# Projections of the stick-breaking heads moved into the attention loop, and the output projection of the next token group moved into the FFN's down projection

**Profile.** One profiled execution on the slowest core, in us unless ns is written; L12 is line 12 of the kernel. 1 busy time (PEld: TensorE's weight loads), 2 busy tenths in 40 slices (PEclk: granted clock), 3 DMA queues, 4 the chain that ended last, 5 costly groups with the idle time before them and its releaser, 6 DMA issues.

```text
span 4765.3 us, 54586 instructions; the slowest of 8 cores (4748.8 to 4765.3 us)
## 1 busy us (share of the span) xinstructions
PE 3308.1 (69%) x17670; PEld 1522.5 (32%) x17880; DVE 1507.4 (32%) x2369; ACT 2373.4 (50%) x2922; POOL 300.2 (6%) x424
## 2 busy tenths in 40 slices
PE   1587786886856555755565556655528888998889
PEld 1355454554521111211121112111103344444444
DVE  2634445344453222222222222322251222122221
ACT  4233242332417899588958987789911111121111
POOL 1100101001020000000000000000030000000000
PEclk8656656556567999888998989789958999999999
DMA  5100000000000000000000000000038544665445
GB/s 135 28 8 7 11 1 10 8 6 5 2 7 7 0 1 1 7 1 0 1 7 1 0 1 1 1 0 1 0 64 139 103 98 96 124 110 102 93 102 102
DMA packets 69636, 165.67 MB, mean 35 GB/s; under 512 B 22128, under 2 KB 30448, under 8 KB 69360
## 3 DMA queue, kind: packets, MB, share of 16 engines
q0 software_dynamic: 37552, 106.44, 13.8%
q1 hardware_dynamic: 31808, 55.72, 3.7%
HBM read 251.79 MB, written 16.78 MB: 56 GB/s over the span
## 4 chain that ended last, share of the span: by engine, by line
PE 55%; ACT 18%; issue 12%; DVE 9%; DMA 4%; POOL 1%; ACTq 0%; DVEq 0%; SPq 0%; POOLq 0%
PE pb L187 53%; ACT X L195 12%; PE pb L191 3%; DVE qr L199 1%; DMA xs<-x 1%; ACT rden L195 1%; DMA ring<-wgu 1%; DVE E L199 1%; DVE qn L199 1%; DVE oT L207 1%; ACT E L195 1%; DVE rs L215 1%; DMA Wd<-w_down 1%; DMA x<-x 1%; ACT qkvT L195 1%
## 5 line engine op out<-in xcount | busy, mean ns | idle before, releaser
L187 PE MATMUL pb<-sp,tri 128*128 128x512 bf16 x1064 | 435.5, 412 | 737.5 <-ACT X L195 726.5
L199 DVE TENSOR_TENSOR A<-E,X 128x1024 bf16<-128x1024 bf16 x576 | 399.0, 693 | 1311.0 <-ACT X L195 1311.0
L195 ACT ACTIVATE sp<-E 128x1024 bf16<-128x1024 bf16 x576 | 608.5, 1056 | 192.8 <-DVE E L199 151.3
L187 PE MATMUL pb<-h2T,ring 128*128 128x512 bf16 x2752 | 622.3, 385 | 37.0 <-DMA ring<-wgu 21.9
L187 PE MATMUL pb<-qkvT 64*128 64x128 bf16 (+1 forms) x2688 | 544.2, 372 | 71.3 <-DVE vaug L211 69.4
L195 ACT ACTIVATE E<-pb 128x1024 bf16<-128x1024 f32 x576 | 585.4, 1016 | 16.1 <-PE pb L187 16.1
L195 ACT ACTIVATE X<-pb 128x1024 bf16<-128x1024 f32 x576 | 580.0, 1007 | 7.0 <-PE pb L187 6.1
L187 PE MATMUL pb<-sp,sl 128*128 128x512 bf16 x1088 | 453.2, 417 | 73.6 <-ACT X L195 71.9
L187 PEld LDWEIGHTS pb<-sp,tri 128*128 128x128 bf16 x1152 | 113.8, 101 | 1045.8 <-issue 991.6
L195 ACT ACTIVATE expS<-pb 128x512 bf16<-128x512 f32 x384 | 225.4, 597 | 373.4 <-PE pb L187 318.6
L187 PEld LDWEIGHTS pb<-h2T,ring 128*128 128x128 bf16 x2816 | 276.3, 99 | 381.2 <-issue 72.4
(11 more groups left out here) (76 smaller groups left out, 2830.3 us busy)
## 6 DMA issues: line engine op xcount, KB each, us to landing
ring<-wgu POOLq DMA_DIRECT2D x176, 512.0 KB, 5.8
xs<-x SPq DMA_DIRECT2D x32, 512.0 KB, 6.2
x<-x SPq DMA_DIRECT2D x32, 512.0 KB, 7.1
out<-x SPq DMA_DIRECT2D x32, 512.0 KB, 2.6
Wp<-w_pairs POOLq DMA_DIRECT2D x8, 768.0 KB, 8.9
Wd<-w_down POOLq DMA_DIRECT2D x2, 2816.0 KB, 31.1
ropeb<-rope SPq DMA_DIRECT2D x64, 64.0 KB, 1.9
Wo<-w_out POOLq DMA_DIRECT2D x1, 2048.0 KB, 24.5
```

Source lines behind the costliest of these rows:

```text
L187: return lambda e: e.matmul(out, lhsT=lhsT, rhs=rhs, start=start, stop=stop, **kw)
L195: return lambda e: e.activation(out=out, in_=in_, func=func, **kw)
L199: return lambda e: e.tensor_tensor(out=out, in0=in0, in1=in1, op=op)
```

**Starting point.**

| what | value |
|---|---|
| time, median of 2 runs | 4765.97 us |
| profiled execution, its own time | 4766.88 us |
| its span (slowest core, core 6) | 4765.3 us |
| PE busy | 3308.1 us (69%) |
| ACT busy | 2373.4 us (50%) |
| DVE busy | 1507.4 us (32%) |
| ACT E<-pb, 576 times | 1016 ns each |
| ACT sp<-E, 576 times | 1056 ns each |
| ACT X<-pb, 576 times | 1007 ns each |
| DMA x<-x, 512 KB | 7.1 us from issue to landing |
| DMA out<-x, 512 KB | 2.6 us from issue to landing |
| PE / ACT busy, 1925 to 1945 us (projections of a pair) | 19.89 / 3.14 us, clock 1.00 |
| PE / ACT busy, 2800 to 2900 us (steps of a pair) | 56.88 / 92.67 us, clock 0.93 |
| PE / ACT busy, 3600 to 4765 us (FFN) | 1063.20 / 186.64 us, clock 0.94 |

**Computes.**

```python
h = _rmsnorm(x, attn_norm_w[l])
proj = jnp.einsum('bsd,de->bse', h, w_in[l])          # x: (8, 4096, 1024)
# group A: 8 heads, dilated window attention (not touched here)
# group B: 8 heads, stick-breaking attention
def one_block(args):
    qblk, bidx = args
    z = jnp.einsum('bhqd,bhkd->bhqk', qblk, k) * scale
    causal = (kpos[None, :] < qpos[:, None])[None, None]
    log_beta = jax.nn.log_sigmoid(z)
    log_keep = jnp.where(causal, jax.nn.log_sigmoid(-z), 0.0)
    suffix = lax.cumsum(log_keep, axis=3, reverse=True) - log_keep
    a = jnp.where(causal, jnp.exp(log_beta + suffix), 0.0)
    return jnp.einsum('bhqk,bhkd->bhqd', a.astype(v.dtype), v)
...
mixed = concat(_rmsnorm(o_dil), _rmsnorm(o_sb))
x = x + jnp.einsum('bse,ed->bsd', mixed, w_out[l])
h = _rmsnorm(x, ffn_norm_w[l])
x = x + jnp.einsum('bsf,fd->bsd', jax.nn.silu(h @ w_gate) * (h @ w_up), w_down[l])
```

**Patch.** In the stick-breaking part only the projections of the first 512 tokens stand ahead of the steps of a pair. Those of token slice G+1 (q, k, v and the transposes of v, four pieces) are emitted within the steps of G: a piece for each of its first four steps, behind the matmuls with V2 of the step before it in the pipeline, into the PSUM bank (6 or 7) that the output of G+1 will use. VectorE copies every piece out. The one list of resources for q and k and the one for V2 are split by token slice. In the FFN, the output projection of block b4 of the next token group is emitted right behind the down projection and the store of block b4, and these groups rotate over four PSUM banks instead of two.

```diff
         for pi in pairsB:
             load_pair_weights(pi)
-            proj_fm(0, 0, 0.125, lambda ts: r_qk[ts * 4:(ts + 1) * 4])
-            proj_fm(128, 1, 1.0, lambda ts: r_qk[ts * 4:(ts + 1) * 4])
-            proj_fm(256, 2, 1.0, lambda ts: [r_v[ts]])
-            for g8 in range(4):
-                bk = 2 + g8 % 2
-                for j in range(8):
-                    tb = g8 * 8 + j
-                    P.op("pe", TR(bT[bk][:, j * 128:(j + 1) * 128], qkvT[:, 2, tb * 128:(tb + 1) * 128], ident[:]),
...
+            def proj_piece(ts, which, bk):
+                tsl = slice(ts * 512, (ts + 1) * 512)
+                if which < 3:
+                    col0 = which * 128
+                    for c in range(8):
+                        P.op("pe", MM(banks[bk], Wp[:, c, col0:col0 + 128], hT[:, c, tsl], c == 0, c == 7),
+                             reads=[r_Wp] + r_hT[ts * 4:(ts + 1) * 4], writes=[bres[bk]], inc=(c == 7))
+                    wr = [r_q[ts]] if which == 0 else (r_k[ts * 4:(ts + 1) * 4] if which == 1 else [r_v[ts]])
+                    P.op("dve", TS(qkvT[:, which, tsl], banks[bk], 0.125 if which == 0 else 1.0, ALU.mult),
+                         reads=[bres[bk]], writes=wr)
+                else:
+                    for j in range(4):
+                        tb = ts * 4 + j
+                        P.op("pe", TR(bT[bk][:, j * 128:(j + 1) * 128], qkvT[:, 2, tb * 128:(tb + 1) * 128], ident[:]),
+                             reads=[r_v[ts], r_const], writes=[bres[bk]], inc=(j == 3))
+                    P.op("dve", CP(V2[:, ts * 4:(ts + 1) * 4, :], bT[bk][:, 0:512].rearrange("p (j d) -> p j d", d=128)),
+                         reads=[bres[bk]], writes=[r_V2s[ts]])
+
+            for w in range(4):
+                proj_piece(0, w, 6 + w % 2)
...
                 if 0 <= i - 3 < n:
                     pe_pv(i - 3)
+                if 0 <= i - 2 < n:
+                    G_, J_ = steps[i - 2]
+                    jj = (4 * G_ + 3) - J_
+                    if G_ < 7 and jj < 4:
+                        proj_piece(G_ + 1, jj, 6 + (G_ + 1) % 2)
                 if 0 <= i - 1 < n:
                     act_EL(i - 1)
...
         def yd_bank():
-            b = ydr[0] % 2
+            b = ydr[0] % 4
...
+        def step1_block(tt, b4):
+            tbk = tt * 4 + b4
+            tsl = slice(tbk * 128, (tbk + 1) * 128)
+            P.dma("sp", DMA(x1[:, b4, :], x_d[tsl, :]), writes=[r_x1[b4]])
+            for half in range(2):
+                bk = yd_bank()
...
+        for b4 in range(4):
+            step1_block(0, b4)
+        for tt in range(8):
+            finish_norm(tt)
             for fc in range(NFC):
...
                 out_tokens.append(P.dma("sp", DMA(out_d[tbk * 128:(tbk + 1) * 128, :], x1[:, b4, :]),
                                         reads=[r_x1[b4]]))
+                if tt + 1 < 8:
+                    step1_block(tt + 1, b4)
```

More of the change, by code:

```diff
@@ L635, in build @@
         r_A = [Res(fB) for _ in range(3)]
+        r_q = [Res(fB) for _ in range(8)]
+        r_k = [Res(fB) for _ in range(NB)]
+        r_V2s = [Res(fB) for _ in range(8)]
         for pi in pairsB:
             load_pair_weights(pi)
-            proj_fm(0, 0, 0.125, lambda ts: r_qk[ts * 4:(ts + 1) * 4])
-            proj_fm(128, 1, 1.0, lambda ts: r_qk[ts * 4:(ts + 1) * 4])
-            proj_fm(256, 2, 1.0, lambda ts: [r_v[ts]])
-            for g8 in range(4):
-                bk = 2 + g8 % 2
-                for j in range(8):
-                    tb = g8 * 8 + j
-                    P.op("pe", TR(bT[bk][:, j * 128:(j + 1) * 128], qkvT[:, 2, tb * 128:(tb + 1) * 128], ident[:]),
-                         reads=r_v + [r_const], writes=[bres[bk]], inc=(j == 7))
-                P.op("dve", CP(V2[:, g8 * 8:(g8 + 1) * 8, :], bT[bk].rearrange("p (j d) -> p j d", d=128)),
-                     reads=[bres[bk]], writes=[r_V2])
+            def proj_piece(ts, which, bk):
[17 more added lines that the diff above has]
+                proj_piece(0, w, 6 + w % 2)
             steps = [(G, J) for G in range(8) for J in range(4 * G + 3, -1, -1)]
@@ L660, in pe_z @@
                                   qkvT[hs, 0, G * 512:(G + 1) * 512], True, True),
-                         reads=r_qk, writes=[bres[2 * k + h]], inc=(h == 1))
+                         reads=[r_q[G], r_k[J]], writes=[bres[2 * k + h]], inc=(h == 1))
             def act_EL(i):
@@ L705, in pe_pv @@
                                   skip_group_check=True),
-                         reads=[r_V2, r_A[a_]], writes=[bres[ob]], inc=(h == 1))
+                         reads=[r_V2s[J // 4], r_A[a_]], writes=[bres[ob]], inc=(h == 1))
                 if last:
@@ L768, in yd_bank, with finish_norm @@
         def yd_bank():
-            b = ydr[0] % 2
+            b = ydr[0] % 4
             ydr[0] += 1
             return b
[L773 to L789, removed]
+        def step1_block(tt, b4):
[4 more added lines that the diff above has]
+                bk = yd_bank()
+                hsl = slice(half * 512, (half + 1) * 512)
+                for c in range(8):
+                    P.op("pe", MM(banks[bk], oT[:, c, tsl], Wo[:, c, hsl], c == 0, c == 7),
+                         reads=[r_Wo] + [r_oT[cc][tt] for cc in range(8)], writes=[bres[bk]], inc=(c == 7))
+                P.op("dve", TT(x1[:, b4, hsl], banks[bk], x1[:, b4, hsl], ALU.add),
+                     reads=[bres[bk]], writes=[r_x1[b4]])
+            P.op("act", ACTV(junk2[:], x1[:, b4, :], AF.Square, accum_out=ss2[:, b4:b4 + 1]),
+                 reads=[r_x1[b4]], writes=[r_junk2, r_ss2])
+        def finish_norm(tt):
             P.op("act", ACTV(ss2[:, 4:8], ss2[:, 0:4], AF.Sqrt, scale=1.0 / D, bias=EPS), reads=[r_ss2], writes=[r_ss2])
@@ L795, in build @@
                      reads=[r_x1[b4], r_ss2, r_fnw], writes=[r_h2[s_]])
-                bk = 2 + trr % 2
-                trr += 1
+                bk = yd_bank()
                 for c in range(8):
@@ L803, in build @@
                      reads=[bres[bk]], writes=[r_h2T[b4]])
+        gur = 0
+        for b4 in range(4):
+            step1_block(0, b4)
+        for tt in range(8):
+            finish_norm(tt)
             for fc in range(NFC):
```

**After the run.** Change in run time: +5.9%.

The changed kernel takes 5043.22 us (median) where the kernel before takes 4767.04 us in the same comparison; the ratio is 1.0591, 95% interval 1.0554 to 1.0627. That is 276 us slower. The forecast was 4900 us, 133 us more than before: the direction held, the size was half of the measured one.

The account below looks back on a forecast made before the run. TensorE bounds between pairs, ScalarE in the steps: 168 us won, against 260 us from a new loop in 84 diagonal steps and 40 us for the clock; attention about 130 us longer, FFN about nothing, so 4900 us, 4825 to 4980.

Parts of the forecast that it names:

- what bounds the stretch between pairs, and its price: Between two stick-breaking pairs: TensorE bounds, mostly projections; 49.3 us become about 7, so 168 us go over four pairs.
- the loop and that nothing hides it: Diagonal steps: copy ahead of mask, piece behind V2 matmuls; 6.9 us a step where 3.77, 260 us over 84, no ScalarE slack.
- the fixed part of the loop: Diagonal steps, without the eight matmuls: A 0.69, V2 0.4, copy 0.69, mask 0.69, sp 1.06, X 1.01, handovers about 0.6 us.
- the matmuls of a piece: Diagonal steps: eight matmuls 1.75 us, plus 0.5 us a step (40 us in all) for an estimated clock near 0.75.
- the FFN: Between token groups: most of the 31 us gap goes, but down projection grows and last x load waits; about nothing, within 30 us.
- The rival that was named: Diagonal steps: copy done before the mask is due, pieces vanish in TensorE's idle time, 168 us kept, 4600 us; over 2% faster 0.08.

**Why the direction was right and the size was not.**

The cause of the loss: in a diagonal step VectorE has to copy a projection piece out before it comes to the causal mask of that step, and the piece stands on TensorE behind work that cannot begin before ScalarE has finished X. So ScalarE waits for VectorE, VectorE for TensorE and TensorE for ScalarE. In the diagonal steps that were read, a turn took 3.77 us before and 9.02 us after; ScalarE's wait for the mask, over all steps, grew from 151.3 to 590.6 us, by 439.3 us. Against that stand 141.5 us won, and the kernel got 276 us slower, 5043 us where it took 4767. With only the copy moved behind the mask that wait was 196.5 us and the kernel took 4637 to 4645 us instead of 5043, 2.6% less than the kernel before.

**Right: what bounds the stretch between pairs, and its price.** The prediction had 49.3 us there before, 7 after, 168 us won. It became 10.7 us: the first piece waits 1.4 us for the last product A and its V2 matmuls, the 24 projection matmuls take 8.0 us where 0.22 us each would give 5.3, since they start at the half clock (the first nine took 4.02 us), and the transposes wait 0.9 us for the copy of v. That is 38.6 us won for a pair, 154 by this boundary; what is left of the measured times after the wait for the mask is 141.5 us. The term was some 14 to 27 us too large.

**Right: the loop and that nothing hides it.** The prediction named the copy ahead of the mask and the piece behind the V2 matmuls and said that ScalarE has no slack later to win the time back. With only the copy put behind the mask the kernel was about 400 us faster than with it ahead, and with the pieces in steps that have no mask about 310 us faster. The Trainium skill, "PSUM — Partial Sum Buffer", section "Engine vs sequencer instructions", says that the queues of ScalarE and VectorE are strictly first in, first out, and that matmuls start and complete in program order; the trace agrees, with a mask whose input was ready at 2222.53 and that began at 2227.89.

**Wrong: the fixed part of the loop, 1.4 us forecast and 2.6 measured.** The fixed part is what a piece adds to a turn apart from its eight matmuls. The sum let the V2 matmuls start as soon as the product A was done, 0.83 us after A began. But the cumulative-sum matmuls of the next step and its z stand ahead of them, and those wait for X to have read the only pair of banks of that sum. In the step that was read they take 1.14 + 0.53 us, so the V2 matmuls start 1.71 us after A began, not 0.83 (0.69 for A and a handover). For z an experiment shows that it is in the loop: with z put behind the piece the wait fell by 34.5 us on the mean of the cores, 0.41 us a step. For the cumulative sum it rests on the order of the rows: with two of its four matmuls left out in 56 steps the wait fell by only 10.6 us, 0.19 us a step. A second thing the sum left out is that the q piece of a block goes into the PSUM bank of the output just finished and waits for its copy, 22.7 us in all or 0.27 for each piece. With one matmul in place of eight in each piece the wait was still 244.8 us above that of the kernel before; less that one matmul it is 2.58 us a piece against the 1.38 that the forecast had (6.9 less 1.75 and 3.77). Over 84 pieces the missing 1.2 us are 101 us, the main part of the miss; how they divide among cumulative sum, z, bank and handovers is settled only for z.

**Wrong, less so: the matmuls of a piece, 2.25 us forecast and 2.65 measured.** They cost 0.33 us each (194.5 us for 588), between the 0.22 us at the full 2.4 GHz and the 0.43 at 1.2. The forecast took a clock of 0.75 for them, which no row had shown. That is another 34 us. Both terms together are 135 us of the 139 by which the pieces were underrated (300 us forecast, 439.3 measured).

**Right within its bound: the FFN.** Forecast nothing within 30 us; that half alone gave a ratio of 1.0017 (0.9979 to 1.0054). The gap between two token groups shrank from 31.0 to 19.3 us, and the output projection's matmuls that left it stand in the down projection now.

**The rival that was named.** That VectorE would get the copy done before the mask was due, for 4600 us, did not happen with the order as it is; it is close to what the kernel does once the copy stands behind the mask. The error of 143 us is then, within 3 us: pieces 139 us too low, the gain at the pair starts some 27 too high (168 against 141.5), and 20 us the other way behind the attention part, most of which is scatter between cores.

**What to carry to other kernels.**

Work put into an engine's idle time is free only if nothing that the bounding engine waits for stands behind it in any in-order queue: look at the instruction that drains the filler, that is, copies its result out (here a 0.69 us copy) as well as at the filler, and emit it behind the operation that is due first. To price such a loop, list everything that each engine runs between its wait and the filler, in program order, and not only what the filler depends on. If an interleaving makes a kernel slower, move the drain before you give up the interleaving: here that was the difference between 5.9% slower and 2.6% faster.

**What the hardware showed beyond that.**

TensorE's granted clock was lower where the loop made it wait. The rows are of the second half of the stick-breaking part, before (core 6), changed (core 7) and with the copy behind the mask (core 5): stretch, its us, TensorE busy us and instructions, clock, DMA share, GB/s.

```profile
2400.00:3460.00 1060.00, 635.09 (x2741) 0.90 0.01 1
```
```profile
2400.00:3740.00 1340.00, 790.24 (x3171) 0.87 0.01 2
```
```profile
2400.00:3340.00 940.00, 591.28 (x2623) 0.94 0.01 1
```

The last two kernels give TensorE the same instructions in the same order, and only the place of VectorE's copies differs, so the lower clock is a result of the waits here. In the changed kernel the eight matmuls of a piece took 3.18 us in the step shown, at a granted clock of 0.58 from 2224.00 to 2227.20, in a burst that followed an idle time of 3.61 us ahead of the cumulative sum. With the copy behind the mask the second piece of a block took 1.90 us at a clock of 1.00, but the first still took 3.57 us at 0.50. The low clock made the waits longer in turn: by an estimate from 0.33 us for a matmul in the loop and 0.22 at full clock, 0.11 us for each, about 74 us over 672 of them. The Trainium skill, "TensorE: Matmul & The Clock Gate", section "HAM oscillation — how this bites in real kernels", tells of a kernel in which short groups of matmuls alternate with DMA waits and each group begins at the half clock. The trace agrees in part: the groups alternate with waits for ScalarE, and the piece ran at 0.43 us from matmul to matmul, but its group had begun at 0.26 us, in the cumulative sum.
